# Cached-key transposes as tasks inside the prompt attention loop of a hybrid trunk layer

### What does this kernel compute?

```python
def stick_breaking(q, k, v, q_pos, k_pos):
    z = jnp.einsum('bqhd,bkhd->bhqk', q.astype(jnp.float32), k.astype(jnp.float32)) / math.sqrt(HEAD_DIM)
    mask = (k_pos[None, :] < q_pos[:, None])[None, None]
    log_1mb = jnp.where(mask, jax.nn.log_sigmoid(-z), 0.0)
    after = lax.cumsum(log_1mb, axis=3, reverse=True) - log_1mb
    w = jnp.where(mask, jnp.exp(jax.nn.log_sigmoid(z) + after), 0.0)
    return jnp.einsum('bhqk,bkhd->bqhd', w.astype(v.dtype), v)

def hybrid_layer(x, k_past, v_past, conv_past, ...):
    ...
    k_all = jnp.concatenate([k_past.astype(k.dtype), k], axis=1)
    v_all = jnp.concatenate([v_past.astype(v.dtype), v], axis=1)
    o_attn = stick_breaking_blocks(q, k_all, v_all, P).reshape(B, T, ATTN_W)
    ...
    x = x + (jax.nn.silu(h2 @ w_gate) * (h2 @ w_up)) @ w_down
    return x, k, v, new_conv
```

### What was edited?

Stage B0 goes away as a block. Its loads are recorded at the start of B1's block: the four value loads first, then each key load with the first task that uses it. The transposes become 16 tasks per head group, each with 8 transposes (four key blocks, two heads) into one single-buffered PSUM tile and one copy on VectorE; before, copies were of four heads each, alternating between ScalarE and VectorE, from two PSUM tiles. A task is recorded ahead of stage1 at every step with `it % 8 == 4`, so at 4, 12, ... 124. Matmuls of the sample units name `kTs` and `Vs` as read.

```diff
-                    with contextlib.ExitStack() as esB0, nc.Block() as blk:
-                        kst = [sb(f"kst{i}", [128, 4, 512], BF, esB0) for i in range(2)]
-                        pT2 = [ps(f"pT2{i}", [128, 4, 512], BF, esB0) for i in range(2)]
...
-                        for q4 in range(4):
-                            dma('pool', Vs[:, q4 * 8:(q4 + 1) * 8, :], cvv[:, q4 * 8:(q4 + 1) * 8, hg * 512:(hg + 1) * 512], 'vs', w=["Vs"])
-                        for g in range(8):
-                            i2 = g % 2
-                            dma('pool', kst[i2][:, :, :], ckv[:, g * 4:(g + 1) * 4, hg * 512:(hg + 1) * 512], f"kst{i2}", w=[f"kst{i2}"])
-                            for j in range(4):
-                                for h in range(4):
-                                    tr(pT2[i2][:, h, j * 128:(j + 1) * 128], kst[i2][:, j, h * 128:(h + 1) * 128],
-                                       r=[f"kst{i2}", "ident"], w=[f"pT2{i2}"])
-                            cp('act' if g % 2 == 0 else 'dve', kTs[:, :, g * 512:(g + 1) * 512], pT2[i2][:, :, :], r=[f"pT2{i2}"], w=["kTs"])
...
+                        kst = [sb(f"kst{i}", [128, 4, 512], BF, esB1) for i in range(2)]
+                        pT2 = ps("pT2", [128, 2, 512], BF, esB1)
...
+                        for q4 in range(4):
+                            dma('pool', Vs[:, q4 * 8:(q4 + 1) * 8, :], cvv[:, q4 * 8:(q4 + 1) * 8, hg * 512:(hg + 1) * 512], 'vs', w=["Vs"])
+                        b0_tasks = []
+                        for g in range(8):
+                            def load_k(g=g):
+                                dma('pool', kst[g % 2][:, :, :], ckv[:, g * 4:(g + 1) * 4, hg * 512:(hg + 1) * 512], f"kst{g % 2}", w=[f"kst{g % 2}"])
+                            for half in range(2):
+                                def task(g=g, half=half, load_k=load_k):
+                                    i2 = g % 2
+                                    if half == 0:
+                                        load_k()
+                                    for j in range(4):
+                                        for hh in range(2):
+                                            h = 2 * half + hh
+                                            tr(pT2[:, hh, j * 128:(j + 1) * 128], kst[i2][:, j, h * 128:(h + 1) * 128],
+                                               r=[f"kst{i2}", "ident"], w=["pT2"])
+                                    cp('dve', kTs[:, 2 * half:2 * half + 2, g * 512:(g + 1) * 512], pT2[:, :, :], r=["pT2"], w=["kTs"])
+                                b0_tasks.append(task)
...
                         for it in range(NU + 2):
+                            if it % 8 == 4 and b0_tasks:
+                                b0_tasks.pop(0)()
                             if it < NU:
                                 stage1(it)
...
+                        while b0_tasks:
+                            b0_tasks.pop(0)()
```

More of the change, by code:

```diff
@@ L363, in build @@
                     Vs = sb("Vs", [128, 32, 512], BF, esB)
-                    with contextlib.ExitStack() as esB0, nc.Block() as blk:
-                        kst = [sb(f"kst{i}", [128, 4, 512], BF, esB0) for i in range(2)]
-                        pT2 = [ps(f"pT2{i}", [128, 4, 512], BF, esB0) for i in range(2)]
-                        ckv = d["ck"].rearrange("(j p) n -> p j n", p=128)
-                        cvv = d["cv"].rearrange("(j p) n -> p j n", p=128)
-                        for q4 in range(4):
-                            dma('pool', Vs[:, q4 * 8:(q4 + 1) * 8, :], cvv[:, q4 * 8:(q4 + 1) * 8, hg * 512:(hg + 1) * 512], 'vs', w=["Vs"])
-                        for g in range(8):
-                            i2 = g % 2
-                            dma('pool', kst[i2][:, :, :], ckv[:, g * 4:(g + 1) * 4, hg * 512:(hg + 1) * 512], f"kst{i2}", w=[f"kst{i2}"])
-                            for j in range(4):
-                                for h in range(4):
-                                    tr(pT2[i2][:, h, j * 128:(j + 1) * 128], kst[i2][:, j, h * 128:(h + 1) * 128],
-                                       r=[f"kst{i2}", "ident"], w=[f"pT2{i2}"])
-                            cp('act' if g % 2 == 0 else 'dve', kTs[:, :, g * 512:(g + 1) * 512], pT2[i2][:, :, :], r=[f"pT2{i2}"], w=["kTs"])
[L379 to L383, removed]
                     with contextlib.ExitStack() as esB1, nc.Block() as blk:
@@ L396, in build @@
                         pM = ps("pM", [128, 512], F32, esB1)
+                        kst = [sb(f"kst{i}", [128, 4, 512], BF, esB1) for i in range(2)]
+                        pT2 = ps("pT2", [128, 2, 512], BF, esB1)
+                        ckv = d["ck"].rearrange("(j p) n -> p j n", p=128)
+                        cvv = d["cv"].rearrange("(j p) n -> p j n", p=128)
+                        for q4 in range(4):
[16 more added lines that the diff above has]
+                                b0_tasks.append(task)
                         units = []
@@ L436, in stage1 @@
                             nh = len(u['heads'])
+                            xr = ["kTs"] if seqs[u['seq']]['kind'] == 's' else []
                             for i, (ka, qa, va, col, hn_) in enumerate(u['heads']):
                                 mm(pS[b][:, c0 + col:c0 + col + hn_], ka, qa, i == 0, (i == nh - 1) and u['mask'] is None,
-                                   w=[f"pS{b}"])
+                                   r=xr, w=[f"pS{b}"])
                             if u['mask'] is not None:
@@ L460, in stage2 @@
                             c0, n = u['c0'], u['n']
+                            xr = ["kTs"] if seqs[u['seq']]['kind'] == 's' else []
                             for i, (ka, qa, va, col, hn_) in enumerate(u['heads']):
-                                mm(pW[b][:, c0 + col:c0 + col + hn_], ka, qa, i == 0, False, w=[f"pW{b}"])
+                                mm(pW[b][:, c0 + col:c0 + col + hn_], ka, qa, i == 0, False, r=xr, w=[f"pW{b}"])
                             if u['mask'] is not None:
@@ L479, in stage3 @@
                                 mm(pO[o][:, c0 + col:c0 + col + hn_], va, wtb[b][:, c0 + col:c0 + col + hn_],
-                                   u['first'] and i == 0, u['last'] and i == nh - 1, r=[f"wtb{b}"], w=[f"pO{o}"])
+                                   u['first'] and i == 0, u['last'] and i == nh - 1,
+                                   r=[f"wtb{b}"] + (["Vs"] if seqs[u['seq']]['kind'] == 's' else []), w=[f"pO{o}"])
                             if u['last'] and 'e' not in _os.environ.get("BOFF", ""):
```

### Where does the old version spend its time?

How to read it: one execution, slowest core, us unless ns; L and a number is a source line. 1 busy time by engine, 2 the same in 40 slices (tenths; PEclk the granted TensorE clock), 3 DMA queues, 4 the chain that set the end, 5 groups by cost and what they waited for, 6 DMA issues and landing times. The chain is left out here.

```text
span 3612.4 us, 47756 instructions; the slowest of 8 cores (3586.6 to 3612.4 us)
## 1 busy us (share of the span) xinstructions
PE 2666.7 (74%) x15390; PEld 1226.5 (34%) x15390; DVE 1581.2 (44%) x2645; ACT 1305.9 (36%) x2966; POOL 142.1 (4%) x188
## 2 busy tenths in 40 slices
PE   0878827777468884577761555586599999999999
PEld 0434312222234442222231222233344444444443
DVE  0535305656334441356553222234255555555556
ACT  0545417888435552588873222202100000000000
POOL 0000010000000001000000000000000000000000
PEclk9999958999789997699995777788799999999999
DMA  7333250000442323300004222151734444444443
GB/s 134 106 94 106 77 85 12 1 1 1 94 97 102 105 100 53 56 1 1 1 2 132 72 74 77 42 78 24 93 55 64 65 65 70 71 70 71 71 71 111
DMA packets 203945, 234.85 MB, mean 65 GB/s; under 512 B 6068, under 2 KB 182708, under 8 KB 192692
## 3 DMA queue, kind: packets, MB, share of 16 engines
q0 software_dynamic: 134368, 106.96, 20.4%
q1 hardware_dynamic: 69336, 124.84, 10.8%
HBM read 320.89 MB, written 17.84 MB: 94 GB/s over the span
## 5 line engine op out<-in xcount | busy, mean ns | idle before, releaser
L176 DVE TENSOR_TENSOR x<-x,pD 128x512 f32<-128x512 f32 (+1 forms) x792 | 483.1, 677 | 0.0
L170 ACT ACTIVATE sg<-pGt 128x512 f32<-128x512 f32 x132 | 62.4, 472 | 939.5 <-PE pGt L164 671.6
L164 PE MATMUL pD<-wd,aT 128*128 128x512 bf16 (+1 forms) x1584 | 397.7, 379 | 0.8
L164 PE MATMUL pKV<-wk,hnT 128*128 128x512 bf16 (+1 forms) x1056 | 273.8, 419 | 137.4 <-DMA wv<-w_in 96.3
L164 PE MATMUL pGt<-h2T,wg 128*128 128x512 bf16 (+1 forms) x2112 | 347.4, 318 | 14.0 <-DMA wg<-w_gate 14.0
L176 DVE TENSOR_TENSOR acc<-acc,spb 128x512 f32<-128x512 f32 (+2 forms) x414 | 263.6, 637 | 192.3 <-ACT spb L170 185.0
L164 PE MATMUL pUt<-h2T,wu 128*128 128x512 bf16 (+1 forms) x2112 | 346.0, 317 | 1.9 <-DMA wu<-w_up 1.9
L176 DVE TENSOR_TENSOR aT<-pUt,sg 128x512 bf16<-128x512 f32 x132 | 70.3, 532 | 507.6 <-PE pD L164 341.2
L164 PE MATMUL pW<-spb,negTb 128*128 128x512 bf16 (+1 forms) x450 | 166.4, 370 | 167.1 <-ACT spb L170 166.5
L170 ACT ACTIVATE spb<-e 128x512 bf16<-128x512 f32 (+1 forms) x450 | 264.2, 587 | 66.4 <-ACT e L170 1.7
L170 ACT ACTIVATE e<-pS 128x512 f32<-128x512 f32 (+1 forms) x450 | 245.9, 547 | 52.3 <-PE pS L164 52.2
(11 more groups left out here) (145 smaller groups left out, 2798.4 us busy)
## 6 DMA issues: line engine op xcount, KB each, us to landing
xb<-x_ctx SPq DMA_DIRECT2D x64, 1024.0 KB, 4.9
wst<-w_in SPq DMA_DIRECT2D x24, 1024.0 KB, 6.4
wg<-w_gate POOLq DMA_DIRECT2D x22, 1024.0 KB, 12.6
wu<-w_up POOLq DMA_DIRECT2D x22, 1024.0 KB, 16.8
wd<-w_down POOLq DMA_DIRECT2D x22, 1024.0 KB, 7.9
Vs<-cv POOLq DMA_DIRECT2D x8, 1024.0 KB, 9.3
kst<-ck POOLq DMA_DIRECT2D x16, 512.0 KB, 6.7
x<-x_ctx SPq DMA_DIRECT2D x8, 1024.0 KB, 17.8
```

Of the source, the lines that this page charges most:

```text
L164: S.op('pe', lambda e: e.matmul(out, lhsT=lhsT, rhs=rhs, start=start, stop=stop), r=r, w=w)
L170: S.op('act', lambda e: e.activation(out=out, in_=in_, func=func, **kw), r=r, w=w)
L176: S.op(eng, lambda e: e.tensor_tensor(out=out, in0=in0, in1=in1, op=op), r=r, w=w)
```

### What were the times without the change?

| what | us |
|---|---|
| median of 2 runs | 3709.28 |
| its two runs | 3621.49 and 3797.06 |
| profiled execution, its own time | 3614.24 |
| span of the profiled core (core 5), from first to last instruction | 3612.4 |
| spans of the 8 cores | 3586.6 to 3612.4 |
| PE busy | 2666.7 (74%) |
| DVE busy | 1581.2 (44%) |
| ACT busy | 1305.9 (36%) |
| POOL busy | 142.1 (4%) |

### What was predicted before the run?

The prediction took the kernel to stand still for key loads where the change acts, and the loop to be paced by ScalarE. 79 - 5 - 4 = 70 us off 3614 to 3621 gave about 3548 us, range 3530 to 3580.

### What happened to the run time?

New time over old: 0.9786, so faster.

The changed kernel takes 0.9786 of the time before, with an interval of 0.9774 to 0.9799: 2.14% faster, or 77 us of the 3617 us that the kernel before takes on average (73 to 82 us by the interval). Its median is 3540.39 us. Some runs of both kernels were in a slower state of the chip, which the ratio and the average leave out, so the medians of all runs (3540.39 against 3658.54) can't be set against each other.

A forecast was written before the change was run, and what follows sets the result against it.

The forecast's parts named there:

- The mechanism: First head group's attention loop: TensorE, in order, stops at the first task until the first key tile lands, at about 519.7.
- The fifth unit's scores: Fifth unit's pS matmul, first head group: starts near 520.7 instead of 559.63, 39 us earlier; about 40 in the second.
- within 2%: Whole kernel: time stays within 2% of before, chance 0.53, against 0.45 for faster and 0.02 for slower by over 2%.
- The low clock after the stop: Attention loop behind the stop: TensorE resumes at its low clock, and a few units cost 2 us per head group.
- The time taken away: Stretch before the fifth unit's pS: 39 us saved in the first head group, about 40 in the second, together 79.
- The tasks: Attention loop: tasks overfill one unit in eight by a few tenths; 30 tasks at 0.15 us cost 5 us.
- The prediction's rival: All 192 prompt units per group stay at low clock, 0.4 us each: 150 us lost, about 3700; slower by over 2%: 0.02.

### Why was the prediction right in its mechanism and wrong in its verdict?

**The outcome and its cause.** The change made the kernel 2.14% faster, 77 us. The cause is the order of the work: the waits for the seven later key tiles, and the transposes and copies between them, left the path that leads to the attention loop, because the loop's prompt units, which need no cached keys, now run in between. From the first transposes to the fifth unit's scores the median core took 41.0 and 41.3 us before, in the two head groups, and takes 0.8 us now. With all the tasks recorded ahead of the loop again and everything else as in the change, the kernel took 1.0018 of the time before, so the rest of the change, taken together, brings no gain.

**The mechanism was forecast.** The prediction said that the value loads still come first and TensorE, in order, stops at the first task, inside the loop, until the first key tile lands. The trace shows it: 37.12 and 34.03 us of idle time on the slowest core, ended by that load. The fifth unit's scores, forecast to start about 39 us earlier in the first head group and 40 in the second, start 40.3 and 40.5 us earlier on the median core. The Trainium skill, "TensorE: Matmul & The Clock Gate", section "The mechanism" (of Part 3), says that matmuls start and end in program order, without reordering. This trace agrees: the pS matmul of the fifth unit, which had all its data, started at 523.69, right behind the transposes that had been held until 522.88.

**Where it was wrong: on which side of 2%.** The prediction put 70 us as the sum, 3548 us, and gave "within 2%" the larger chance (0.53 against 0.45 for faster). The time was 3540, inside the range given, but the gain was just clear of the 2% line (0.9774 to 0.9799). The step that failed is the size of the terms, above all the price of the low clock. Three were off, and the two larger errors went the same way:

- The low clock after the stop was put at 2 us in each head group, 4 in all, and cost 0.3 and 0.4, 0.7 in all: from the fifth to the eleventh unit's exponential ScalarE takes 10.76 and 10.89 us (medians of the cores) against 10.50 in both groups before. After the stop 512-column matmuls take 0.63 us from 523.69 on, 0.49 at 526.68 and 0.38 from 527.01 on. But the loop of before also began at the low clock, and its fifth unit too had matmuls of 0.63 us, as these rows of the kernel before show; the prediction charged the change with all of it.

```profile
559.63 0.63 PE L164 MATMUL pS<-qTc,kTc 128*128 128x512 bf16 x1
...
560.97 0.38 PE L164 MATMUL pW<-accbf,negonesb 128*128 128x512 bf16 x1
```

- The time taken away was put at 79 us and is 80.8 (40.3 + 40.5). It was read on one core, on which 39.9 us passed from the first transposes to the fifth unit's scores in the first head group; on the median core it was 41.0.
- The tasks were put at 5 us, as units that overfill by a few tenths, and the loop grew by about 6 us behind its eleventh unit (3.5 and 2.5 us), but not in the way forecast. In the steady loop a task was free: with the first task at step 28, the exponentials kept their 1.75 us through it, since ScalarE paces the loop and TensorE had 0.4 us idle in each unit. Nearly all of the growth came in the first seven units behind the ends of query sequences. It hangs on where the tasks stand: with the tasks at steps 28, 36 and so on the same way grew by 3.7 and 2.9 us, with the tasks at steps 0, 8, 16 and so on by 0.8 and 0.2 us, and with no task in the loop by 2.0 and -0.2 us. So tasks at steps 0, 8, 16 and so on cost nothing that shows; why those of the change cost time behind the ends of sequences was not tested.

80.8 less the 6.5 us by which the loop grew from the fifth unit on (3.9 and 2.6) is 74 us, and the stretches of the two blocks themselves give 36.1 + 38.9 = 75.0; the ratio's 73 to 82 us holds both. 2% of 3617 us are 72.3 us, so the side that the prediction took hung on less than 3 us, and an error of that size in one term was enough.

**The way it could have gone to the other side did not happen.** The prediction's rival was a loop that stays at the low clock after the stop, about 150 us lost. In the changed kernel the granted clock was 0.55 while TensorE stood still and 1.00 again from 528 to 545 us, as these windows show (start and end, length, busy time of PE, PE's weight loads, DVE, ACT and POOL with their counts, then clock, share of DMA and GB/s):

```profile
486.00:522.00 36.00, 0.00 (x0) 0.00 (x0) 1.12 (x2) 0.33 (x1) 4.13 (x5) 0.55 0.81 118
528.00:545.00 17.00, 13.25 (x58) 4.69 (x59) 11.56 (x21) 15.53 (x30) 0.75 (x1) 1.00 0.23 31
```

The rival's price was about right, but it was paid for less than two units: at the low clock the fifth unit took 2.14 us (from its pS matmul at 523.69 to the next at 525.83) against 1.75 in the steady loop.

**What the change leaves.** It removed about half of what the cached keys cost on this path. The other half is the stop for the first tile. With the first task moved from step 4 to step 28 and nothing else changed, the kernel took 0.961 of the time before (0.9594 to 0.9626), 64 us less than with the change as it is: the tile had landed by then and TensorE did not wait for a key tile at all. With the first task at step 0, so that no unit runs ahead of the stop, the ratio was 0.9823, 13 us more (10 us by the blocks' own stretches): the four units ahead of the stop are a small part of the gain. Issuing the first key loads ahead of the value loads might also shorten or remove the stop; that was not tried.

### What carries over to other kernels?

Work that is spread into another loop pays in full only if its first piece stands behind the landing of its input: TensorE took its matmuls in order here, so a task placed ahead of its data stopped the whole loop (37 us), while the same task 24 steps later was free. So read the issue-to-landing time of the first load, with everything queued ahead of it, and place the first consumer behind it, or move its load to the front. When a sum ends close to a line, charge the change only with what the kernel before does not pay already (the low clock at the loop's start was worth 3 us here), and read the terms on all cores (one core against the median was worth 1 to 2 us).

### What did the hardware show beside?

TensorE's clock falls at the end of nearly every query sequence of the attention loop, not only in the long stop. While the sum of squares of a finished output is formed, TensorE is idle for 2.60 us and soon after for 0.21 us; the loop then goes on at the low one of the two levels, 1.2 GHz. Timeline of the changed kernel, TensorE, and two windows of the same core, of the loop ahead of such an end and of the matmuls behind it (columns as above):

```profile
550.78 0.58 PE L164 MATMUL pM<-onesms,osqh 128*128 128x128 bf16 x4 [2.60 <-DVE osqh L185]
551.58 0.59 PE L164 MATMUL pM<-onesms,osql 128*128 128x128 bf16 x4 [0.21 <-DVE osql L176]
...
553.55 0.63 PE L164 MATMUL pS<-qTc,kTc 128*128 128x512 bf16 x1
```

```profile
530.00:546.00 16.00, 12.29 (x54) 4.29 (x55) 10.43 (x19) 14.68 (x29) 0.75 (x1) 1.00 0.24 33
551.90:554.00 2.10, 2.10 (x12) 1.20 (x10) 0.21 (x2) 1.17 (x3) 0.00 (x0) 0.50 0.00 0
```

The granted clock is 1.00 before the pause and 0.50 behind it, and the 512-column matmul takes 0.63 us instead of 0.38. The kernel before has the same pauses of 2.6 us at the same places, with matmuls of 0.63 us behind most of them.
